# Four of the gathered half rows added by TensorE, and two tail half rows gathered while block B's matrix is made

## The chip, the cores and the metric

The kernel runs on one core of a Trainium2 chip. The metric is the device time of one execution in microseconds; lower is better. Three executions of the kernel before took 3427.1, 3434.25 and 3434.84 us.

## The reference

The model is a two-layer encoder trunk over 256 tokens of 2048 channels. Layer 0 mixes with a convolution module, layer 1 with stick-breaking attention; both end in a PEER channel mixer, which is where the change lies:

```
q = (x @ w_q).reshape(tokens, 8 heads, 2, 128);  sc = q . sub_keys
top 16 of each half -> 256 candidates -> the best 16: experts, gates = softmax
h    = einsum("thkd,td->thk", u_tab[experts], x)
coef = gates * gelu(h)
out  = einsum("thk,thkd->td", coef, v_tab[experts])
x    = layer_norm(ALPHA * x + out)
```

So each token picks 128 of 16384 experts, and its output is the sum of 128 rows of `v_tab` (2048 numbers each), each times its own coefficient. All of it is in float32.

## The kernel before

Tokens lie on the 128 partitions, in two blocks: block A is tokens 0 to 127 (`tb` = 0), block B the rest (`tb` = 1). Slot n // 2 of block n % 2 is "tile n", so there are 256 tiles (`TILES`) in a layer.

The sum over V is split by columns. The **first halves** (columns 0 to 1023) are gathered: tile n is an indirect DMA issued by POOL (GpSimd) that fetches for each token the first half of one expert's row, 128 x 1024 float32, 512 KB. VectorE (DVE) multiplies it by the tile's column of `coef` and adds it to the block's sum in PSUM (`add`, line 1651; banks 0 and 1 for A, 4 and 5 for B). The **second halves** are a dense product: TensorE (PE) multiplies, for each of 128 keys, the tokens' row of a coefficient matrix (`mix[0]` for A in `work`, `mix[1]` for B in `ring`) with 128 x 1024 of V that SyncE's queue streams into `all_v` and, for the last four, `last_v` (`weigh`, line 924).

The **ring** has six tiles (`add_tile`, `G_RING` = 6), four in `work` and two in `more_add`. POOL issues the gather of tile n + 6 when the add of tile n has counted `g_used` up. `g_used` is one counter for both sides and goes up in the order of n.

**The coefficient matrix of block B** is made in 16 rounds (`ROUNDS`), after the last dot products with U have given `coef` (`weights(1)`). In each round DVE makes four sets of masks (`mask_round`, line 1671), ACT (ScalarE) weighs sets 0 and 1 (`weigh_set`, line 1234), POOL weighs sets 2 and 3 (line 610), PE multiplies each set (`mix_round`, line 856), and ACT copies the product from PSUM to `mix[1]` (`take_round`, line 1157). There is one buffer for each set, so a mask of round r + 1 waits until PE has used that set in round r. Ahead of the rounds PE places ALPHA times x in the four banks of the first halves (`residual`, line 718, four matmuls, `x_scaled`), and behind them in the banks of the second halves. In the first ten rounds (`FIRST_ADDS`) DVE adds one gathered tile behind its masks, tile r in round r, and POOL issues the gather of tile 6 + r behind its weighing. Rounds 10 to 15 have neither. Then the dense stream starts, and DVE and POOL go through tiles 10 to 243.

**The tail** is the last 12 tiles (`TAIL`), six of each block. They are gathered into the room of `mix[0]`, so POOL waits until the dense product is done (`d_used`) and then issues the six of block A and after them the six of block B (line 639). ACT makes six diagonal matrices from A's coefficients (line 1256), and PE adds A's six tiles by multiplying each with its diagonal (line 941). DVE first takes the statistics of the second halves (line 1759), then adds B's six tiles, and then normalises block A and block B. In layer 0 SyncE's queue starts loading the K weights when the tail tile 7 has landed.

The order of each engine's work is written out by hand: each engine runs its own program in order, and semaphores tie them.

## Time and profile before

| | us |
|---|---|
| three runs | 3427.1, 3434.25, 3434.84 (median 3434.25) |
| the profiled execution's own time | 3431.66 |
| its span in the trace | 3429.1 |
| PE, DVE, POOL, ACT busy | 2907.3, 2493.9, 1625.5, 816.9 |
| block B's matrix, layer 0: first PE round to first dense matmul | 1128.07 to 1185.89 |
| the same in layer 1 | 2876.29 to 2934.11 |
| dense product of layer 1, from there to its last matmul's end | 3383.9 |

The trace counts from the span's start. A timeline row gives the start, the time covered, the engine, the line of kernel.py, what is written and read, and in brackets how long the engine had been idle before it and what ended the idle time. Several equal instructions in a row are one line with xN. The two layers run the same code for the PEER mixer, and the rows of one stand for both unless the text says otherwise.

### The profile page before, as it was taken

The numbers are of one execution on the slowest core, as the hardware profiler recorded it, in microseconds if no ns is written. First come the engines' busy times: TensorE is split into PE (matmuls) and PEld (weight loads), VectorE is DVE, ScalarE is ACT, GpSimd is POOL, SyncE is SP. The second block draws the span as 40 slices with busy tenths as digits, with TensorE's granted clock in tenths as the row PEclk, the third lists the DMA queues.
The fourth block names the chain that finished last, engine by engine and source line by source line (L and its number), as shares of the span: only waits on it lengthen the run. The fifth ranks groups of instructions, "written<-read, shape, count | busy, mean of one in ns | idle before, by whom it ended". The sixth has DMA issues, their size and how long they took to land.

```text
span 3429.1 us, 46010 instructions
## 1 busy us (share of the span) xinstructions
PE 2907.3 (85%) x15235; PEld 2233.8 (65%) x15235; DVE 2493.9 (73%) x3594; ACT 816.9 (24%) x1236; POOL 1625.5 (47%) x1373
## 2 busy tenths in 40 slices
PE   8999886667777799999799998967767777999995
PEld 7887876667777544444598977866667776444442
DVE  6995699787888866666643645888878888766666
ACT  1015322223433400000233533321224334100000
POOL 0000576776766544444300002867776775544443
PEclk9999998888989999999899999988888899999998
DMA  7434369999999599999754434499999997899998
GB/s 249 147 123 172 123 262 422 422 422 418 408 421 422 180 410 409 408 409 410 257 204 166 146 136 142 159 417 422 422 421 392 422 422 284 322 410 406 409 409 320
DMA packets 293886, 1108.01 MB, mean 323 GB/s; under 512 B 21972, under 2 KB 120852, under 8 KB 220692
## 3 DMA queue, kind: packets, MB, share of 16 engines
q0 software_dynamic: 147456, 805.37, 58.0%
q1 hardware_dynamic: 146324, 301.26, 24.4%
q8 instruction: 62, 1.02, 0.1%
q14 instruction: 44, 0.36, 0.0%
HBM read 1104.45 MB, written 2.10 MB: 323 GB/s over the span
## 4 chain that ended last, share of the span: by engine, by line
DMA 21%; PE 14%; DVE 7%; issue 5%; POOL 4%; ACT 1%; DVEq 0%; POOLq 0%; another core or an unknown queue 0%; ACTq 0%
DMA ring<-in_peer_u,index_now 10%; DMA more_add<-in_peer_v,index_add 8%; PE ps L679 7%; PE ps L701 5%; DVE ps L1651 2%; POOL ring L536 2%; DVE ring L1605 2%; DMA work<-in_peer_v,index_add 1%; POOL w_lo L520 1%; PE ps L881 1%; DVE hot_set L1671 1%; ACT w_hi L1028 1%; DVE ps L1469 0%; DMA work<-in_peer_v,index_v 0%; PE ps L718 0%
## 5 line engine op out<-in xcount | busy, mean ns | idle before, releaser
L536 POOL DMA_INDIRECT ring<-in_peer_u,index_now x508 | 862.4, 1698 | 360.6 <-DVE ring L1605 157.5
L1605 DVE SCALAR_TENSOR_TENSOR ring<-ring,x_tok 128x2048 f32<-128x2048 f32 x382 | 872.0, 2292 | 196.2 <-DMA ring<-in_peer_u,index_now 183.8
L924 PE MATMUL ps<-all_v,mix 128*128 128x512 f32 x1984 | 851.8, 592 | 0.0
L924 PEld LDWEIGHTS ps<-all_v,mix 128*128 128x128 f32 x1984 | 377.0, 190 | 474.5 <-issue 474.3
L1651 DVE SCALAR_TENSOR_TENSOR ps<-work,coef,ps 128x1024 f32<-128x1024 f32 x340 | 437.4, 1289 | 240.9 <-DMA work<-in_peer_v,index_add 219.5
L520 POOL TENSOR_TENSOR w_lo<-ring,w_hi 128x512 fp32r<-128x512 f32 x136 | 179.3, 1354 | 851.6 <-ACT w_hi L1028 833.2
L887 PE MATMUL ps<-x_dot,work 128*128 128x128 f32 x4096 | 515.8, 287 | 73.2 <-ACT work L1182 42.2
L887 PEld LDWEIGHTS ps<-x_dot,work 128*128 128x128 f32 x4096 | 494.3, 201 | 101.1 <-ACT work L1182 78.3
L881 PE MATMUL ps<-ident,ring 128*128 128x128 f32 x2016 | 310.2, 320 | 171.3 <-DMA ring<-in_peer_u,index_now 166.5
L626 POOL DMA_INDIRECT work<-in_peer_v,index_add x288 | 272.1, 945 | 297.4 <-DVE ps L1651 224.1
L1182 ACT ACTIVATE work<-ps 128x1024 f32<-128x1024 f32 x256 | 253.2, 1024 | 659.4 <-PE ps L881 652.9
L881 PEld LDWEIGHTS ps<-ident,ring 128*128 128x128 f32 x2016 | 283.8, 168 | 185.4 <-issue 100.8
L1399 DVE TENSOR_TENSOR w_lo<-ring,w_hi 128x2048 fp32r<-128x2048 f32 x78 | 178.8, 2293 | 255.1 <-ACT w_hi L1028 255.1
L679 PE MATMUL ps<-x_hi,w_hi 128*128 128x256 f32 x1024 | 296.3, 289 | 19.8 <-POOL w_lo L520 13.1
L679 PE MATMUL ps<-x_hi,w_lo 128*128 128x256 f32 x1024 | 292.2, 285 | 0.0
L679 PE MATMUL ps<-x_lo,w_hi 128*128 128x256 f32 x1024 | 292.2, 285 | 0.0
L1651 DVE SCALAR_TENSOR_TENSOR ps<-more_add,coef,ps 128x1024 f32<-128x1024 f32 x160 | 205.8, 1289 | 108.0 <-DMA more_add<-in_peer_v,index_add 98.9
L1028 ACT ACTIVATE w_hi<-ring 128x2048 fp32r<-128x2048 f32 x112 | 214.0, 1913 | 222.8 <-PE ps L701 157.8
L742 PE MATMUL ps<-x_chan,ring 128*128 128x256 f32 x1024 | 221.6, 379 | 0.8 <-ACT x_chan L1012 0.8
L1256 ACT ACTIVATE work<-ident,coef 128x128 f32<-128x128 f32 x12 | 3.7, 390 | 907.0 <-issue 453.6
L626 POOL DMA_INDIRECT more_add<-in_peer_v,index_add x144 | 135.1, 938 | 168.8 <-DVE ps L1651 130.8
L679 PEld LDWEIGHTS ps<-x_hi,w_hi 128*128 128x128 f32 x1024 | 199.1, 194 | 23.7 <-issue 18.7
(193 smaller groups left out, 3419.1 us busy)
## 6 DMA issues: line engine op xcount, KB each, us to landing
all_v<-in_peer_v SPq DMA_DIRECT2D x248, 512.0 KB
ring<-in_conv_w_in SPq DMA_DIRECT2D x16, 2048.0 KB, 8.8
ring<-in_peer_w_q SPq DMA_DIRECT2D x16, 2048.0 KB, 9.1
ring<-in_attn_w_kv SPq DMA_DIRECT2D x16, 2048.0 KB, 8.9
ring<-in_conv_w_out SPq DMA_DIRECT2D x8, 2048.0 KB, 7.7
ring<-in_attn_w_q SPq DMA_DIRECT2D x8, 2048.0 KB, 8.3
ring<-in_attn_w_o SPq DMA_DIRECT2D x8, 2048.0 KB, 7.6
ring<-in_peer_u,index_now POOLq DMA_INDIRECT x508
```

The lines of the kernel that those rows point to most:

```text
L520: last = pool.tensor_tensor(out=half_as(w_lo, u)[:, part] if whole else half_as(w_lo, u)[:, part[1], :], in0=raw_half(u)[:, part] if whole ...
L536: pool.indirect_dma_start(tile, None, u_tab, bass.IndirectOffsetOnAxis(ap=index_now[:, half, s:s + 1], axis=0)).then_inc(landed_in, 16)
L626: pool.indirect_dma_start(add_tile(k), None, v_tab, bass.IndirectOffsetOnAxis(ap=index_add[:, half, k % TB, k // TB:k // TB + 1], axis=0)) ...
L679: mm = pe.matmul(ps[:, j, 0:S], w, xx, start=(k == 0 and t == 0), stop=(k == KC - 1 and t == 2))
L742: mm = pe.matmul(ps[:, bank, kind * S:(kind + 1) * S], panel_chan(panel_now)[:, k, (bank % 2) * P:(bank % 2 + 1) * P], x_chan[:, k, :], st ...
L881: mm = pe.transpose(turned_banks(h)[:, c, :], (first_tile if opening else u_tile)(s)[:, k * P:(k + 1) * P], ident[:, :])
L887: mm = pe.matmul(ps[:, 2 + e, 0:P], u_chan[:, h, c, :], x_dot[:, h * (KC // 2) + c, :], start=(h == 0 and c == 0), stop=(h == 1 and c == K ...
L924: mm = pe.matmul(ps[:, dense_bank(tb, q), :], mix[tb][:, row, :], tile[:, q * 512 - HALF:(q + 1) * 512 - HALF], start=False, stop=True, sk ...
L1028: act.activation(half_as(w_hi, u), raw_half(u), ACT.Copy).then_inc(w_rounded, 1)
L1182: act.activation(u_chan[:, h, :, :], turned_banks(h), ACT.Copy).then_inc(u_taken, 1)
L1605: dve.scalar_tensor_tensor(out=tile, in0=tile, scalar=1.0, in1=x_tok[:, tb, :], op0=ALU.mult, op1=ALU.mult, accum_out=coef[:, tb, slot]).t ...
L1651: dve.scalar_tensor_tensor(out=add_sum(tb), in0=tile, scalar=coef[:, tb, slot], in1=add_sum(tb), op0=ALU.mult, op1=ALU.add).then_inc(g_use ...
```

## The change

Four things are done, in each layer.

1. Tiles 0 to 3 are no longer added by DVE. ACT makes four diagonal matrices from their coefficients (in a room shared with `taps`), ahead of its first weighing, and PE adds each tile with two matmuls of 128 x 512, ahead of the first round. DVE's `ring_add` runs for rounds 4 to 9 only, and DVE no longer waits for `x_scaled` behind the first masks. Tile 4's add waits for all four of PE's.
2. The tail tiles 10 (block A) and 11 (block B) get the first halves of `x_tok` as their room, which are free once `x_scaled` has been counted. POOL issues these two gathers in round 10, behind that round's weighing.
3. The tail behind the dense product has ten gathers in place of 12: A's 0, 2, 4, 6, 8, then B's 1, 3, 5, 7, 9. PE begins with tile 10, DVE with tile 11.
4. In layer 0 SyncE's queue waits for tail tile 5, the third of block B behind the dense product, in place of 7, the fourth.

```
@@ -36,7 +36,9 @@
 SETS = 4
 PAIR = 2
 FIRST_ADDS = 10
+PE_ADDS = 4
 TAIL = 12
+TAIL_ORDER = ((10, 0, 2, 4, 6, 8), (11, 1, 3, 5, 7, 9))
 OPEN_GATHERS = 24
 DOUBLE = 2
 OPEN_TILES = 2
...
@@ -71,6 +73,7 @@
     HALF = D // 2
     TILES = TB * SLOTS
     ADDS = TILES - TAIL // TB
+    TILE_USES = [-(-(TILES - TAIL - k) // G_RING) for k in range(G_RING)]
     BATCHES = P // BATCH
     ROUNDS = P // (SETS * PAIR)
     LOOP_ADDS = (TILES - TAIL) // G_RING // 2 * 2 * G_RING
...
@@ -131,7 +134,9 @@
         NB_IN = 2 * KC
         vec_at = nc.sbuf_base
         vec = sb("vec", [P, NB_IN + 3 * KC])
-        taps = sb("taps", [P, W * KC])
+        taps_room = sb("taps_room", [P, PE_ADDS * P])
+        taps = taps_room[:, 0:W * KC]
+        add_diag = taps_room[:, :].rearrange("p (n c) -> p n c", c=P)
         stats = sb("stats", [P, TB, Q, 6])
         mv = sb("mv", [P, TB, 2])
         lnv = sb("lnv", [P, TB, 3])
...
@@ -257,6 +262,7 @@
         tail_row = [sem(f"tail_row{i}") for i in range(TAIL)]
         tail_diag, tail_sum = sem("tail_diag"), sem("tail_sum")
         dense_stats = sem("dense_stats")
+        diag_made = sem("diag_made")
         gelu_done, coef_done = sem("gelu_done"), sem("coef_done")
         slot_ready, slot_taken = sem("slot_ready"), sem("slot_taken")
         hot_made, hot_ready = sem("hot_made"), sem("hot_ready")
...
@@ -351,6 +357,8 @@
 
         def tail_tile(j):
 
+            if j >= TAIL - TB:
+                return x_tok[:, j - (TAIL - TB), 0:HALF]
             return work[:, j * HALF:(j + 1) * HALF]
 
         def tail_weight(j):
...
@@ -467,7 +475,7 @@
             load_v(0)
 
             sp.wait_ge(d_used, D_RING + NKEY)
-            sp.wait_ge(tail_row[TAIL - 5], 16)
+            sp.wait_ge(tail_row[TAIL_ORDER[1][3]], 16)
             for p in range(PANELS):
                 load_split(attn_w_kv, P_K + p, p)
             load_rows(2)
...
@@ -598,6 +606,13 @@
                         add_tile(n % G_RING), None, v_tab,
                         bass.IndirectOffsetOnAxis(ap=index_v[:, n % TB, n // TB:n // TB + 1], axis=0)).then_inc(g_row[n % G_RING], 16)
 
+                def gather_tail(j):
+
+                    n = TILES - TAIL + j
+                    pool.indirect_dma_start(
+                        tail_tile(j), None, v_tab,
+                        bass.IndirectOffsetOnAxis(ap=index_v[:, n % TB, n // TB:n // TB + 1], axis=0)).then_inc(tail_row[j], 16)
+
                 for n in range(G_RING):
                     if n == 2:
                         pool.wait_ge(h_steps, 2 + 2 * NT * GROUPS * TB * (layer + 1))
...
@@ -612,6 +627,11 @@
                                            op=ALU.mult).then_inc(set_weighed_pool, 1)
                     if r < FIRST_ADDS:
                         gather_add(G_RING + r)
+                    if r == FIRST_ADDS:
+                        pool.wait_ge(x_scaled, (layer + 1) * TB)
+                        pool.wait_ge(u_used, ND + (layer + 1) * TB * GROUPS * ND)
+                        for tb in range(TB):
+                            gather_tail(TAIL_ORDER[tb][0])
                 for n in range(G_RING + FIRST_ADDS, OPEN_GATHERS):
                     gather_add(n)
 
...
@@ -634,11 +654,9 @@
                 for n in range(LOOP_ADDS, TILES - TAIL):
                     gather_add(n)
                 pool.wait_ge(d_used, D_RING + (layer + 1) * NKEY)
-                for j in (*range(0, TAIL, TB), *range(1, TAIL, TB)):
-                    n = TILES - TAIL + j
-                    pool.indirect_dma_start(
-                        tail_tile(j), None, v_tab,
-                        bass.IndirectOffsetOnAxis(ap=index_v[:, n % TB, n // TB:n // TB + 1], axis=0)).then_inc(tail_row[j], 16)
+                for tb in range(TB):
+                    for j in TAIL_ORDER[tb][1:]:
+                        gather_tail(j)
                 if layer == 0:
                     pool.wait_ge(w_split, U_K)
                     for u in range(2):
...
@@ -909,6 +927,13 @@
                     for q in range(Q // 2):
                         mm = residual(tb, q)
                     mm.then_inc(x_scaled, 1)
+                for n in range(PE_ADDS):
+                    pe.wait_ge(diag_made, layer * PE_ADDS + n + 1)
+                    pe.wait_ge(g_row[n], (layer * TILE_USES[n] + 1) * 16)
+                    for q in range(Q // 2):
+                        mm = pe.matmul(ps[:, Q * (n % TB) + q, :], add_diag[:, n, :], add_tile(n)[:, q * 512:(q + 1) * 512],
+                                       start=False, stop=True, skip_group_check=True)
+                    mm.then_inc(g_used, 1)
                 with pe.Fori(0, ROUNDS) as i:
                     mix_round(i)
 
...
@@ -934,8 +959,8 @@
                     pe.wait_ge(v_last[k % 2], (2 * layer + k // 2 + 1) * 16)
                     mm = weigh(full * D_RING + k, last_v[:, k % 2, :]).then_inc(d_used, 1)
                 pe.wait_ge(g_used, G_RING + layer * ADDS + TILES - TAIL)
-                for j in range(0, TAIL, TB):
-                    pe.wait_ge(tail_diag, layer * (TAIL // TB) + j // TB + 1)
+                for m, j in enumerate(TAIL_ORDER[0]):
+                    pe.wait_ge(tail_diag, layer * (TAIL // TB) + m + 1)
                     pe.wait_ge(tail_row[j], (layer + 1) * 16)
                     for q in range(Q // 2):
                         mm = pe.matmul(ps[:, q, :], tail_weight(j), tail_tile(j)[:, q * 512:(q + 1) * 512],
...
@@ -1225,6 +1250,10 @@
 
                 gelu_of(1)
                 take_coef(1)
+                act.wait_ge(coef_done, (layer + 1) * TB)
+                for n in range(PE_ADDS):
+                    act.activation(add_diag[:, n, :], ident[:, :], ACT.Copy,
+                                   scale=coef[:, n % TB, n // TB:n // TB + 1]).then_inc(diag_made, 1)
                 act.wait_ge(slot_taken, layer * TB + 2)
 
                 def weigh_set(i, m):
...
@@ -1251,7 +1280,7 @@
                     take_round(i, 1)
 
                 act.wait_ge(d_used, D_RING + (layer + 1) * NKEY)
-                for j in range(0, TAIL, TB):
+                for j in TAIL_ORDER[0]:
                     slot = (TILES - TAIL + j) // TB
                     act.activation(tail_weight(j), ident[:, :], ACT.Copy, scale=coef[:, 0, slot:slot + 1]).then_inc(tail_diag, 1)
                 norm(2 * layer + 1, 0)
...
@@ -1728,20 +1757,17 @@
                 dve.wait_ge(iota_copied, layer + 1)
                 mask_round(0)
 
-                uses = [-(-(TILES - TAIL - k) // G_RING) for k in range(G_RING)]
+                uses = TILE_USES
 
                 def ring_add(n):
 
                     k = n % G_RING
-                    add(g_row[k], add_tile(k), n % TB, ((layer * uses[k] + n // G_RING + 1) * 16, G_RING + layer * ADDS + n - 1),
+                    add(g_row[k], add_tile(k), n % TB, ((layer * uses[k] + n // G_RING + 1) * 16, G_RING + layer * ADDS + (n if n == PE_ADDS else n - 1)),
                         slice(n // TB, n // TB + 1))
 
-                for n in range(ROUNDS):
-                    if n:
-                        mask_round(n)
-                    else:
-                        dve.wait_ge(x_scaled, (layer + 1) * TB)
-                    if n < FIRST_ADDS:
+                for n in range(1, ROUNDS):
+                    mask_round(n)
+                    if PE_ADDS <= n < FIRST_ADDS:
                         ring_add(n)
                 turns = (TILES - TAIL - FIRST_ADDS) // G_RING - 1
                 with dve.Fori(0, turns) as i:
...
@@ -1757,9 +1783,9 @@
                 for tb in range(TB):
                     for q in range(Q // 2, Q):
                         dve.bn_stats(stats[:, tb, q, :], ps[:, Q * tb + q, :]).then_inc(dense_stats, 1)
-                for j in range(1, TAIL, TB):
+                for m, j in enumerate(TAIL_ORDER[1]):
                     n = TILES - TAIL + j
-                    add(tail_row[j], tail_tile(j), 1, ((layer + 1) * 16, G_RING + layer * ADDS + TILES - TAIL + j // TB),
+                    add(tail_row[j], tail_tile(j), 1, ((layer + 1) * 16, G_RING + layer * ADDS + TILES - TAIL + m),
                         slice(n // TB, n // TB + 1))
                 norm(2 * layer + 1, 0, lambda q: mixer_sum(0, q))
                 if layer == 0:
```

## Rows read from the trace of the kernel before

**Rows 1.** The profile page, costliest groups: line, engine, operation, count, busy, mean ns, idle.

```profile
...
L924 PE MATMUL ps<-all_v,mix 128*128 128x512 f32 x1984 | 851.8, 592 | 0.0
```

**Rows 2.** Windows: engine busy us (count), granted clock, DMA share, GB/s.

```profile
...
1123.00:1126.00 3.00, 3.00 (x5) 1.37 (x5) 2.06 (x4) 1.56 (x5) 2.38 (x4) 0.50 0.88 276
1126.00:1129.00 3.00, 3.00 (x14) 1.69 (x13) 0.73 (x1) 0.00 (x0) 1.17 (x2) 0.96 0.95 329
...
2873.00:2877.00 4.00, 4.00 (x16) 2.09 (x15) 2.47 (x5) 1.56 (x5) 3.37 (x5) 1.00 0.92 297
2890.00:2930.00 40.00, 27.74 (x192) 23.23 (x192) 37.45 (x54) 27.13 (x71) 21.12 (x31) 1.00 0.31 92
2934.00:3360.00 426.00, 426.00 (x994) 188.63 (x993) 267.61 (x208) 0.00 (x0) 202.86 (x243) 1.00 1.03 407
...
3396.00:3412.00 16.00, 12.21 (x24) 5.11 (x24) 10.21 (x12) 0.00 (x0) 6.07 (x7) 0.89 0.83 332
```

**Rows 3.** Timeline of PE, layer 1's block B: start, us, work, idle before and releaser.

```profile
...
2872.86 3.60 PE L718 MATMUL ps<-x_tok,alpha_ident 128*128 128x512 f32 x8
2876.29 1.95 PE L856 MATMUL ps<-hot_set 128*128 128x128 f32 x16
2879.36 0.71 PE L856 MATMUL ps<-hot_set 128*128 128x128 f32 x4 [1.12 <-ACT hot_set L1234]
...
2911.59 0.71 PE L856 MATMUL ps<-hot_set 128*128 128x128 f32 x4 [0.99 <-ACT hot_set L1234]
...
2914.73 0.71 PE L856 MATMUL ps<-hot_set 128*128 128x128 f32 x4 [0.55 <-ACT hot_set L1234]
2915.72 1.60 PE L856 MATMUL ps<-hot_set 128*128 128x128 f32 x12 [0.28 <-ACT hot_set L1234]
...
2934.11 26.34 PE L924 MATMUL ps<-all_v,mix 128*128 128x512 f32 x61
```

**Rows 4.** Timeline of PE, layer 0's block B.

```profile
...
1123.02 5.22 PE L718 MATMUL ps<-x_tok,alpha_ident 128*128 128x512 f32 x8
1128.07 1.95 PE L856 MATMUL ps<-hot_set 128*128 128x128 f32 x16
```

**Rows 5.** Timeline of DVE, layer 1's block B.

```profile
...
2876.49 1.29 DVE L1651 SCALAR_TENSOR_TENSOR ps<-work,coef,ps 128x1024 f32<-128x1024 f32 x1 [1.53 <-PE ps L718]
2877.69 2.48 DVE L1671 TENSOR_TENSOR hot_set<-ps,by_slot 128x512 f32<-128x512 f32 x4
2880.08 1.28 DVE L1651 SCALAR_TENSOR_TENSOR ps<-work,coef,ps 128x1024 f32<-128x1024 f32 x1
...
2927.69 2.47 DVE L1651 SCALAR_TENSOR_TENSOR ps<-more_add,coef,ps 128x1024 f32<-128x1024 f32 x2
```

**Rows 6.** Timeline of ACT, layer 1's block B.

```profile
...
2873.44 1.28 ACT L1234 ACTIVATE hot_set<-hot_set,by_slot 128x128 f32<-128x128 f32 x4
```

**Rows 7.** Timeline of ACT, end of layer 1.

```profile
...
3383.92 1.87 ACT L1256 ACTIVATE work<-ident,coef 128x128 f32<-128x128 f32 x6 [453.39 <-PE ps L924]
```

**Rows 8.** Timeline of POOL, layer 1's block B.

```profile
...
2872.43 0.95 POOL L597 DMA_INDIRECT work<-in_peer_v,index_v  x1 [0.31 <-issue]
...
2911.89 1.21 POOL L610 TENSOR_TENSOR hot_set<-hot_set,by_slot 128x256 f32<-128x256 f32 x2 [0.62 <-DVE hot_set L1671]
2914.70 1.21 POOL L610 TENSOR_TENSOR hot_set<-hot_set,by_slot 128x256 f32<-128x256 f32 x2 [1.60 <-DVE hot_set L1671]
```

**Rows 9.** Timeline of PE, end of layer 1.

```profile
...
3374.49 9.39 PE L924 MATMUL ps<-last_v,mix 128*128 128x512 f32 x16 [7.62 <-DMA last_v<-in_peer_v]
```

**Rows 10.** Timeline of POOL, end of layer 1; six of block A, six of B.

```profile
...
3388.05 0.94 POOL L597 DMA_INDIRECT work<-in_peer_v,index_v  x1 [0.30 <-issue]
3389.30 0.94 POOL L639 DMA_INDIRECT work<-in_peer_v,index_v  x1 [0.30 <-issue]
...
3396.75 0.94 POOL L639 DMA_INDIRECT work<-in_peer_v,index_v  x1 [0.30 <-issue]
...
3402.96 0.94 POOL L639 DMA_INDIRECT work<-in_peer_v,index_v  x1 [0.30 <-issue]
```

**Rows 11.** Timeline of DVE, end of layer 1.

```profile
...
3395.98 2.48 DVE L1759 BATCH_NORM_STATS2 stats<-ps 128x6 f32<-128x512 f32 x4
3403.73 8.25 DVE L1651 SCALAR_TENSOR_TENSOR ps<-work,coef,ps 128x1024 f32<-128x1024 f32 x6 [5.27 <-DMA work<-in_peer_v,index_v]
3411.90 1.29 DVE L1456 BATCH_NORM_STATS2 stats<-ps 128x6 f32<-128x512 f32 x2
```

More of the change, by code:

```diff
@@ L38 @@
 FIRST_ADDS = 10
+PE_ADDS = 4
 TAIL = 12
+TAIL_ORDER = ((10, 0, 2, 4, 6, 8), (11, 1, 3, 5, 7, 9))
 OPEN_GATHERS = 24
@@ L73, in build @@
     ADDS = TILES - TAIL // TB
+    TILE_USES = [-(-(TILES - TAIL - k) // G_RING) for k in range(G_RING)]
     BATCHES = P // BATCH
@@ L133, in build @@
         vec = sb("vec", [P, NB_IN + 3 * KC])
-        taps = sb("taps", [P, W * KC])
+        taps_room = sb("taps_room", [P, PE_ADDS * P])
+        taps = taps_room[:, 0:W * KC]
+        add_diag = taps_room[:, :].rearrange("p (n c) -> p n c", c=P)
         stats = sb("stats", [P, TB, Q, 6])
@@ L352, in tail_tile @@
         def tail_tile(j):
+            if j >= TAIL - TB:
+                return x_tok[:, j - (TAIL - TB), 0:HALF]
             return work[:, j * HALF:(j + 1) * HALF]
@@ L614, in _ @@
                         gather_add(G_RING + r)
+                    if r == FIRST_ADDS:
+                        pool.wait_ge(x_scaled, (layer + 1) * TB)
+                        pool.wait_ge(u_used, ND + (layer + 1) * TB * GROUPS * ND)
+                        for tb in range(TB):
+                            gather_tail(TAIL_ORDER[tb][0])
                 for n in range(G_RING + FIRST_ADDS, OPEN_GATHERS):
@@ L636, in _ @@
                 pool.wait_ge(d_used, D_RING + (layer + 1) * NKEY)
-                for j in (*range(0, TAIL, TB), *range(1, TAIL, TB)):
-                    n = TILES - TAIL + j
-                    pool.indirect_dma_start(
-                        tail_tile(j), None, v_tab,
-                        bass.IndirectOffsetOnAxis(ap=index_v[:, n % TB, n // TB:n // TB + 1], axis=0)).then_inc(tail_row[j], 16)
+                for tb in range(TB):
+                    for j in TAIL_ORDER[tb][1:]:
+                        gather_tail(j)
                 if layer == 0:
@@ L911, in peer @@
                     mm.then_inc(x_scaled, 1)
+                for n in range(PE_ADDS):
+                    pe.wait_ge(diag_made, layer * PE_ADDS + n + 1)
+                    pe.wait_ge(g_row[n], (layer * TILE_USES[n] + 1) * 16)
+                    for q in range(Q // 2):
+                        mm = pe.matmul(ps[:, Q * (n % TB) + q, :], add_diag[:, n, :], add_tile(n)[:, q * 512:(q + 1) * 512],
+                                       start=False, stop=True, skip_group_check=True)
+                    mm.then_inc(g_used, 1)
                 with pe.Fori(0, ROUNDS) as i:
@@ L936, in peer @@
                 pe.wait_ge(g_used, G_RING + layer * ADDS + TILES - TAIL)
-                for j in range(0, TAIL, TB):
-                    pe.wait_ge(tail_diag, layer * (TAIL // TB) + j // TB + 1)
+                for m, j in enumerate(TAIL_ORDER[0]):
+                    pe.wait_ge(tail_diag, layer * (TAIL // TB) + m + 1)
                     pe.wait_ge(tail_row[j], (layer + 1) * 16)
@@ L1039, in _ @@
             act.wait_ge(vec_t, 2)
-            act.activation(taps[:, :], ps[:, 7, 0:W * KC], ACT.Copy).then_inc(vec_taken, 1)
+            act.activation(taps, ps[:, 7, 0:W * KC], ACT.Copy).then_inc(vec_taken, 1)
             act.wait_ge(vec_taken, 2)
@@ L1227, in peer @@
                 take_coef(1)
+                act.wait_ge(coef_done, (layer + 1) * TB)
+                for n in range(PE_ADDS):
+                    act.activation(add_diag[:, n, :], ident[:, :], ACT.Copy,
+                                   scale=coef[:, n % TB, n // TB:n // TB + 1]).then_inc(diag_made, 1)
                 act.wait_ge(slot_taken, layer * TB + 2)
@@ L1253, in peer @@
                 act.wait_ge(d_used, D_RING + (layer + 1) * NKEY)
-                for j in range(0, TAIL, TB):
+                for j in TAIL_ORDER[0]:
                     slot = (TILES - TAIL + j) // TB
@@ L1729, in peer @@
                 mask_round(0)
-                uses = [-(-(TILES - TAIL - k) // G_RING) for k in range(G_RING)]
+                uses = TILE_USES
                 def ring_add(n):
                     k = n % G_RING
-                    add(g_row[k], add_tile(k), n % TB, ((layer * uses[k] + n // G_RING + 1) * 16, G_RING + layer * ADDS + n - 1),
+                    add(g_row[k], add_tile(k), n % TB, ((layer * uses[k] + n // G_RING + 1) * 16, G_RING + layer * ADDS + (n if n == PE_ADDS else n - 1)),
                         slice(n // TB, n // TB + 1))
-                for n in range(ROUNDS):
-                    if n:
-                        mask_round(n)
-                    else:
-                        dve.wait_ge(x_scaled, (layer + 1) * TB)
-                    if n < FIRST_ADDS:
+                for n in range(1, ROUNDS):
+                    mask_round(n)
+                    if PE_ADDS <= n < FIRST_ADDS:
                         ring_add(n)
@@ L1759, in peer @@
                         dve.bn_stats(stats[:, tb, q, :], ps[:, Q * tb + q, :]).then_inc(dense_stats, 1)
-                for j in range(1, TAIL, TB):
+                for m, j in enumerate(TAIL_ORDER[1]):
                     n = TILES - TAIL + j
-                    add(tail_row[j], tail_tile(j), 1, ((layer + 1) * 16, G_RING + layer * ADDS + TILES - TAIL + j // TB),
+                    add(tail_row[j], tail_tile(j), 1, ((layer + 1) * 16, G_RING + layer * ADDS + TILES - TAIL + m),
                         slice(n // TB, n // TB + 1))
```

10 lines of the change are left out of this document (8 added, 2 removed).

## The prediction

> **What bounds the kernel now.** I read first the page's costliest groups, then windows over block B's stage, and then the timelines of the engines there and at the end of a layer. The reader is to see three stretches.
>
> In the rounds that make block B's matrix the transfers are nearly idle: 92 GB/s at a share of 0.31 [rows 2]. A round with a gathered add takes (2911.59 - 2879.36) / 9 = 3.58 us and one without 2914.73 - 2911.59 = 3.14 us; the first is 2879.36 - 2876.29 = 3.07 us [rows 3]. So DVE sets the pace of the rounds with an add, but an add of 1.29 us [rows 5] costs only 0.44 us of time: without it the loop over ACT and PE ends last.
>
> In the dense stretch both PE and the transfers are full: PE is busy 426.0 of 426.0 us at full clock, the DMA share is 1.03 at 407 GB/s [rows 2]. It cannot start before the rounds end (2934.11) [rows 3], and DVE starts tile 10 only behind its last masks, at 2927.69 [rows 5]. Six tiles are then waiting, whatever happened before; so the dense stream and the chain of gathers both begin relative to the end of the rounds, and a delay there moves the whole stretch.
>
> In the tail the chain runs over POOL. The dense product ends at 3383.88 [rows 9], but POOL is still issuing ring gathers, and its first tail gather goes out at 3389.30 and then one each (3402.96 - 3389.30) / 11 = 1.24 us [rows 10]. Block B's first is issued at 3396.75, DVE starts its six adds at 3403.73 having stood for 5.27 us, and they go one after another, (8.25 - 1.29) / 5 = 1.39 us apart [rows 11]. Then come the norms and the end.
>
> **PE's four adds.** How many records is a matmul? The dense product has 248 rows of `all_v` in two layers, four matmuls each, 992, and the page counts 1984 [rows 1]: two records for each float32 matmul. `residual` is four matmuls of the size of the new ones; from its start to the first round's is 2876.29 - 2872.86 = 3.43 us, 0.86 us each [rows 3]. The change puts 4 tiles x 2 = 8 such matmuls between the two, 8 x 0.86 = 6.9 us. PE stood directly against its next work there, with no idle time shown ahead of the first round, so nothing hides them. Bounds: 6.9 us at full clock, which the rows allow no shorter, and twice that, 13.7 us, at the half clock. In layer 0 `residual` took 1128.07 - 1123.02 = 5.05 us [rows 4]; the window 1123 to 1126 has the clock at 0.50 and the one from 1126 at 0.96 [rows 2]. The clock had come back before the place where the adds start, so I take 6.9 us in both layers.
>
> The Trainium skill ("TensorE: Matmul & The Clock Gate", "What's actually happening") has it that the slower clock is the default after idling and that sustained activity releases it. By that rule the added matmuls, which follow `residual` with no gap, run at 2.4 GHz. The trace agrees, with 0.50 and then 0.96.
>
> What the adds wait for: tile 3's gather is issued at 2872.43 [rows 8] and PE needs it at 2876.29 + 3 x 1.72 = 2881.4, 9.0 us later. The loaded tail takes 3403.73 - 3396.75 = 6.98 us from issue to DVE's start [rows 10, 11], so it has landed: 0, with 1 us as the upper end. The diagonals: ACT made six in 1.87 us [rows 7], so four take 1.25 us ahead of its first weighing (2873.44) [rows 6], ready by about 2874.7. The weighing behind them ends 1.3 us later than 2874.72, at 2876.0, and PE now asks for it at 2883.2. Both are hidden by PE; without that cover they would cost at most 1.3 us. POOL's weighing of sets 2 and 3 is hidden likewise. Queued behind PE's new waits are all rounds, and ACT, DVE and POOL wait for those; the next masks wait until PE has used the first sets, so DVE now stands for about 7 us.
>
> **DVE's four adds removed.** Rounds 1 to 3 fall from 3.58 to 3.14 us: 3 x 0.44 = 1.3 us. Round 0 was 3.07 us although PE had all four sets ready; without the add DVE writes the next mask as soon as PE has used the set, and then ACT's copy and two weighings are in line: I estimate 2.6 us, 0.5 less, between 0 and 0.9. Together 1.8 us, bounds 1.3 and 2.2. The six adds of rounds 4 to 9 keep their 3.58 us. Tile 4's add waits for PE's four, which end ahead of the first round: 0. DVE's wait for `x_scaled` (1.53 us) [rows 5] goes, and what is late in its place is PE's first round.
>
> **Two gathers in round 10.** POOL ends its weighing at 2911.89 + 1.21 = 2913.10 [rows 8]. Two issues at 1.25 us (3389.30 - 3388.05) [rows 10] end at 2915.6; the next weighing began at 2914.70. It is 0.9 us late. Its first product was ready at about 2915.3, and PE reaches set 2 a third through the 1.60 us that start at 2915.72, at 2916.25 [rows 3, 8]. So the delay is just covered: 0.2 us, bounds 0 and 0.9. Rounds 11 to 15 have no gathers, and POOL catches up. The 1 MB itself moves where the share is 0.31: 0.
>
> **The tail.** Block A has one gather fewer ahead of block B's first, which is issued 1.24 us earlier. DVE adds tile 11 in the 5.27 us in which it stood [rows 11], so five adds follow in place of six, 1.39 us less. Together -2.6 us. Lower bound -1.24 alone if a late landing spaces the adds; upper -3.0. PE's tail, with one tile at hand, is no later than before and DVE's adds still end last. In layer 0 the K weights start as much earlier, and they lay under the norms.
>
> **Sum.** Rounds: +6.9 - 1.8 + 0.2 = +5.3 us a layer. Tail: -2.6 us. Net +2.7 us a layer, +5.3 for both. The profiled execution took 3431.66 us (span 3429.1 and 2.6 around it), so 3437.0 us. That is 2.75 above the median of the three runs (3434.25) and would be 3439.6 on its level; I stay with the profile's own time.
>
> **Rivals.** First, *the clock*: the adds, or the rounds displaced by 5 us, fall into a stretch at 1.2 GHz. Each layer in which the eight adds run so pays 6.9 us more: 3443.9 with one, 3450.8 with both, and from one layer on the result is slower than the bound of 0.3%. For: layer 0 is at 0.50 just ahead [rows 2]. Against: layer 1 is at 1.00 throughout, and the adds lengthen unbroken work. Chance 0.12.
>
> Second, *the tail gives nothing back*: landings, not issues, space the last adds, or the five adds of B are held by a transfer that still arrives as late. Then 3431.66 + 2 x 5.3 = 3442.3 us. For: the share is 0.83 in the last window [rows 2]. Against: the gathers are issued at an even 1.24 us and the adds stand at an even 1.39, more than DVE's own 1.29 by only 0.1. Chance 0.10.
>
> Third, *the dense stretch absorbs the delay*: its end is set by bytes, and the two tiles moved and some slack in the ring let it end where it did. Then only the tail counts, 3431.66 - 2 x 2.6 = 3426.5 us. Against: PE's 426.0 of 426.0 us and its fixed start; for: PE stood 7.62 us for the last loads [rows 9], so PE is not the last word there. Chance 0.11.
>
> Fourth, *PE's adds are covered and the four adds of DVE count in full*, because DVE sets the rounds: 1.2 us each (the next mask at 2877.69 less 2876.49) [rows 5], 4.8 us a layer, and the tail's 2.6, less 0.2: 3431.66 - 14.4 = 3417.3 us, faster. It needs PE idle ahead of the first round, and there is none shown. Chance 0.04.
>
> The same page of the Trainium skill ("Back-to-back issue gap") has an isolated matmul of 512 columns at N / 2.4 + 2.5 = 216 ns. With that price eight adds would be 1.7 us. The fifth rival is the mechanism of one pass per matmul: from rows, its floor is one record of 0.43 us, 8 x 0.43 = 3.4 us and a net of -0.8 us a layer, 3430.1 us. The two records of each matmul speak against it. Chance 0.01.
>
> **How the numbers follow.** The forecast has 0.62; its own range is 3432 to 3442 (+1.0 to +5 us a layer, from the bounds above). A change under 0.3%, about 10.3 us, cannot be told from no change in a measurement of this kernel. Faster by more needs the fourth rival or the third with a low run: 0.06. Slower by more comes from the clock (0.12) and the upper ends of the forecast and of the second rival (0.08): 0.20. The rest, 0.74, lies within. The range 3426 to 3446 takes in the third rival and the clock in one layer.
>
> **What would show it.** In the changed profile: 16 records of a new line of PE, 0.43 us apart, between `residual` and the first round; that first round's start to the dense start 1.6 us shorter than the 57.8 us between 2876.29 and 2934.11; rounds 1 to 3 at 3.14 us; POOL's next weighing 0.9 us late; from the dense start to POOL's first tail gather the same 455.2 us (3389.30 - 2934.11); from there to the first statistics of the norm 2.6 us less than 22.6 (3411.90 - 3389.30). The prediction falls if the adds take less than 5 us or the dense stretch changes its length by more than 2 us.

## The result

The changed kernel took 3436.68 us (median of 16 runs, 3430.16 to 3438.8), the kernel before 3429.25 us on the same footing (16 runs, 3426.9 to 3435.45). The medians are 7.4 us apart. The ratio is 1.002, with an interval of 1.0013 to 1.0026, so the change costs 4.5 to 8.9 us: clearly something, but within the 0.3% that was called no change. The forecast was 3437.0 us and +5.3. The profiled execution of after took 3435.98 us, its span is 3434.1 us (3429.1 before).

So the time was right, but not every step. Measured in the two traces from one event to the next (us, layer 0 / layer 1):

| stretch | before | after | change | forecast |
|---|---|---|---|---|
| PE's adds | 0 | 6.87 / 6.86 | +6.9 | +6.9 |
| first round to dense start | 57.82 / 57.82 | 55.45 / 55.46 | -2.4 | -1.6 |
| dense start to POOL's first tail gather | 452.93 / 455.19 | 455.24 / 457.31 | +2.3 / +2.1 | 0 |
| first tail gather to the norm's statistics | 21.80 / 22.60 | 20.13 / 19.93 | -1.7 / -2.7 | -2.6 |
| block B's `coef` to the norm | 538.25 / 539.62 | 543.40 / 543.57 | +5.2 / +4.0 | +2.7 |

The timeline of PE in the kernel after, first layer 0's block B, then layer 1's (start, us, work, idle before and releaser):

```profile
...
1126.65 7.03 PE L934 MATMUL ps<-work,taps_room 128*128 128x512 f32 x16
1133.52 1.95 PE L874 MATMUL ps<-hot_set 128*128 128x128 f32 x16
...
2874.00 3.60 PE L736 MATMUL ps<-x_tok,alpha_ident 128*128 128x512 f32 x8
2877.44 7.03 PE L934 MATMUL ps<-work,taps_room 128*128 128x512 f32 x16
2884.30 1.95 PE L874 MATMUL ps<-hot_set 128*128 128x128 f32 x16
2886.70 0.71 PE L874 MATMUL ps<-hot_set 128*128 128x128 f32 x4 [0.45 <-ACT hot_set L1263]
...
2889.84 0.71 PE L874 MATMUL ps<-hot_set 128*128 128x128 f32 x4 [0.54 <-ACT hot_set L1263]
...
2902.94 0.71 PE L874 MATMUL ps<-hot_set 128*128 128x128 f32 x4 [0.99 <-ACT hot_set L1263]
...
2920.40 0.71 PE L874 MATMUL ps<-hot_set 128*128 128x128 f32 x4 [0.54 <-ACT hot_set L1263]
2921.39 1.74 PE L874 MATMUL ps<-hot_set 128*128 128x128 f32 x12 [0.28 <-ACT hot_set L1263]
...
2939.76 1.45 PE L949 MATMUL ps<-all_v,mix 128*128 128x512 f32 x3
...
3379.69 9.79 PE L949 MATMUL ps<-last_v,mix 128*128 128x512 f32 x16 [7.17 <-DMA last_v<-in_peer_v]
```

The new line is the one with `taps_room`: 16 records in 2884.30 - 2877.44 = 6.86 us, 0.43 us a record and 0.86 us a matmul, and no idle time ahead of the first round behind it. In the kernel before, `residual` and the first round stood there back to back [rows 3]. Round 0 now takes 2886.70 - 2884.30 = 2.40 us where it took 3.07, round 1 takes 3.14 where it took 3.58. The last load's product still stood for its data, 7.17 us where it stood for 7.62 [rows 9]. It ends at 3389.48, 449.7 us behind the dense start; before that was 3383.88 - 2934.11 = 449.8. PE's own dense stream kept its length.

Windows of the kernel after (engine busy us with counts in the order PE, PEld, DVE, ACT, POOL; granted clock, DMA share, GB/s):

```profile
...
1126.70:1133.50 6.80, 6.80 (x17) 3.00 (x16) 0.00 (x0) 0.00 (x0) 0.98 (x1) 1.00 0.48 163
2890.00:2930.00 40.00, 27.90 (x193) 23.38 (x194) 36.92 (x55) 27.62 (x73) 24.27 (x35) 1.00 0.48 144
2940.00:3360.00 420.00, 420.00 (x980) 185.91 (x979) 264.69 (x206) 0.00 (x0) 200.99 (x240) 1.00 1.03 408
3379.76:3389.76 10.00, 9.72 (x16) 3.88 (x16) 7.42 (x6) 0.24 (x1) 2.97 (x4) 0.73 0.77 308
```

The adds of layer 0 ran at a granted clock of 1.00, as the forecast had it and the rival of the clock did not. Their 16 records in 6.87 us also rule out the rival of one pass per matmul, which had 3.4 us. The dense stream is as full as in [rows 2], 1.03 and 408 GB/s. The last of these windows stands out: share 0.77 in the 10 us that begin 440 us behind the dense start. The window of the kernel before in the same place has 0.98:

```profile
...
3345.00:3355.00 10.00, 10.00 (x24) 4.39 (x24) 5.54 (x5) 0.00 (x0) 5.29 (x7) 1.00 1.01 379
3374.11:3384.11 10.00, 9.39 (x16) 3.82 (x16) 8.24 (x7) 0.19 (x1) 5.58 (x6) 0.75 0.98 367
```

The timeline of POOL in the kernel after, from round 10 of block B, then around the end of the dense stream:

```profile
...
2918.93 0.98 POOL L612 DMA_INDIRECT x_tok<-in_peer_v,index_v  x1
2920.22 0.94 POOL L612 DMA_INDIRECT x_tok<-in_peer_v,index_v  x1 [0.31 <-issue]
2921.18 1.19 POOL L625 TENSOR_TENSOR hot_set<-hot_set,by_slot 128x256 f32<-128x256 f32 x2
2923.51 1.21 POOL L625 TENSOR_TENSOR hot_set<-hot_set,by_slot 128x256 f32<-128x256 f32 x2 [1.14 <-DVE hot_set L1700]
...
3347.79 0.94 POOL L646 DMA_INDIRECT more_add<-in_peer_v,index_add  x1 [1.02 <-DVE ps L1680]
3350.01 0.94 POOL L646 DMA_INDIRECT more_add<-in_peer_v,index_add  x1 [1.27 <-DVE ps L1680]
...
3382.27 0.94 POOL L646 DMA_INDIRECT work<-in_peer_v,index_add  x1 [1.58 <-DVE ps L1680]
3388.35 0.94 POOL L646 DMA_INDIRECT work<-in_peer_v,index_add  x1 [5.14 <-DVE ps L1680]
3389.59 0.94 POOL L646 DMA_INDIRECT more_add<-in_peer_v,index_add  x1 [0.30 <-issue]
...
3397.07 0.94 POOL L612 DMA_INDIRECT work<-in_peer_v,index_v  x1 [0.30 <-issue]
...
3403.29 0.94 POOL L612 DMA_INDIRECT work<-in_peer_v,index_v  x1 [0.30 <-issue]
```

The two gathers into `x_tok` take 2.5 us, the weighing starts right behind them, and the next ones have idle time again ahead of them (1.14 us here, then 1.92). The weighing at 2921.18 is 0.8 us late (0.9 was forecast), and in PE's timeline the next round starts on time all the same: 2920.40 is 3.13 us behind the round before. Delay paid: none. But ahead of the gather at 3388.35, seven ahead of the first tail gather (3397.07), POOL stood for 5.14 us. It is tile 237's. The same stretch of POOL in the kernel before:

```profile
...
3342.23 0.94 POOL L626 DMA_INDIRECT more_add<-in_peer_v,index_add  x1 [1.18 <-DVE ps L1651]
3347.05 0.94 POOL L626 DMA_INDIRECT more_add<-in_peer_v,index_add  x1 [3.89 <-issue]
...
3379.19 0.94 POOL L626 DMA_INDIRECT work<-in_peer_v,index_add  x1 [1.66 <-DVE ps L1651]
3380.51 0.94 POOL L626 DMA_INDIRECT work<-in_peer_v,index_add  x1 [0.39 <-issue]
```

There the gather of tile 237 (3380.51) follows the one before it by 1.32 us. POOL's own long stall is at tile 221 (3347.05), 3.89 us, in a place where the changed kernel has 1.27 us (3350.01). The add of DVE that frees the buffer for tile 221, that of tile 215, is this one:

```profile
...
3342.33 1.29 DVE L1651 SCALAR_TENSOR_TENSOR ps<-more_add,coef,ps 128x1024 f32<-128x1024 f32 x1 [0.91 <-DMA more_add<-in_peer_v,index_add]
```

It ended at 3342.33 + 1.29 = 3343.62, and the gather starts 3347.05 - 3343.62 = 3.43 us later.

The timeline of DVE in the kernel after, the start of layer 1's rounds and the end of layer 1:

```profile
...
2884.95 3.19 DVE L1700 TENSOR_TENSOR hot_set<-ps,by_slot 128x512 f32<-128x512 f32 x5 [8.84 <-PE ps L874]
...
3383.63 1.29 DVE L1680 SCALAR_TENSOR_TENSOR ps<-work,coef,ps 128x1024 f32<-128x1024 f32 x1 [2.16 <-DMA work<-in_peer_v,index_add]
...
3387.42 3.76 DVE L1680 SCALAR_TENSOR_TENSOR ps<-work,coef,ps 128x1024 f32<-128x1024 f32 x3
...
3403.74 2.48 DVE L1785 BATCH_NORM_STATS2 stats<-ps 128x6 f32<-128x512 f32 x4
...
3410.23 6.86 DVE L1680 SCALAR_TENSOR_TENSOR ps<-work,coef,ps 128x1024 f32<-128x1024 f32 x5 [2.81 <-DMA work<-in_peer_v,index_v]
3417.00 1.30 DVE L1485 BATCH_NORM_STATS2 stats<-ps 128x6 f32<-128x512 f32 x2
```

DVE idles for 8.84 us, while `residual` ends and PE adds. The add at 3383.63 is tile 231's, counted back from the ring's last tile (243), and frees the buffer for tile 237. It ended at 3384.92, again 3.43 us ahead of the gather (3388.35). So of the 5.14 us of idle time 1.7 are a wait for DVE, and 3.43 lie behind it. At the end there are five adds where there were six [rows 11], (6.86 - 1.29) / 4 = 1.39 us apart, after an idle time of 2.81 us, and the norm's statistics follow. ACT made the four diagonals in 1.27 us (the estimate was 1.25):

```profile
...
2874.38 1.27 ACT L1255 ACTIVATE taps_room<-ident,coef 128x128 f32<-128x128 f32 x4
2875.54 1.27 ACT L1263 ACTIVATE hot_set<-hot_set,by_slot 128x128 f32<-128x128 f32 x4
```

### The profile page after: what moved, and what is told of

The parts are those of the page before. It is cut to its first block, busy times and chain, and to the rows that moved or that the text cites. A ratio compares the mean times of both kernels' runs of the same rounds, so it can differ in the third digit from the quotient of the medians.

```text
span 3434.1 us, 46076 instructions
## 1 busy us (share of the span) xinstructions
PE 2919.5 (85%) x15267; PEld 2236.8 (65%) x15267; DVE 2485.8 (72%) x3586; ACT 816.9 (24%) x1244; POOL 1631.3 (48%) x1373
## 3 DMA queue, kind: packets, MB, share of 16 engines
q8 instruction: 63, 1.03, 0.1%
## 4 chain that ended last, share of the span: by engine, by line
DMA 22%; PE 15%; DVE 5%; issue 4%; POOL 4%; ACT 1%; POOLq 0%; DVEq 0%; ACTq 0%
DMA ring<-in_peer_u,index_now 12%; PE ps L697 7%; DMA work<-in_peer_v,index_add 6%; PE ps L719 5%; DMA more_add<-in_peer_v,index_add 4%; DVE ps L1680 2%; POOL ring L544 2%; POOL w_lo L528 1%; DVE ring L1634 1%; PE ps L899 1%; ACT w_hi L1053 1%; DVE hot_set L1700 0%; DVE ps L1498 0%; PE ps L862 0%; DMA work<-in_peer_v,index_v 0%
## 5 line engine op out<-in xcount | busy, mean ns | idle before, releaser
L1680 DVE SCALAR_TENSOR_TENSOR ps<-work,coef,ps 128x1024 f32<-128x1024 f32 x330 | 424.5, 1289 | 235.5 <-DMA work<-in_peer_v,index_add 221.5
L760 PEld LDWEIGHTS ps<-x_chan,ring 128*128 128x128 f32 x1024 | 194.5, 190 | 27.6 <-ACT x_chan L1037 1.1
```

What stands on the lines that cost most here:

```text
L760: mm = pe.matmul(ps[:, bank, kind * S:(kind + 1) * S], panel_chan(panel_now)[:, k, (bank % 2) * P:(bank % 2 + 1) * P], x_chan[:, k, :], st ...
L1680: dve.scalar_tensor_tensor(out=add_sum(tb), in0=tile, scalar=coef[:, tb, slot], in1=add_sum(tb), op0=ALU.mult, op1=ALU.add).then_inc(g_use ...
```

## The experiments

One question was open: does the tail's gain of 2.6 us a layer exist, and what eats it? "Two gathers moved" means that tiles 10 and 11 of the tail go out in round 10.

**The two halves of the change.** e1_tail_only moves the gathers and gives the first four adds back to DVE; e2_adds_only has PE's adds and leaves the order of the tail.

```
e1:  PE_ADDS = 0                       (the width of taps_room stays 4 * P)
     ...
     for n in range(ROUNDS):
         if n: mask_round(n)
         else: dve.wait_ge(x_scaled, (layer + 1) * TB)
         if n < FIRST_ADDS: ring_add(n)     (tile 4 waits like the others)
e2:  TAIL_ORDER = ((0, 2, 4, 6, 8, 10), (1, 3, 5, 7, 9, 11))
-            if j >= TAIL - TB: return x_tok[...]
-                    if r == FIRST_ADDS: ... gather_tail(...)
     for j in TAIL_ORDER[tb]: gather_tail(j)   (was TAIL_ORDER[tb][1:])
```

> Part 2 to 4 of the change alone (two tail gathers in round 10, tail of ten); DVE adds tiles 0 to 3 as before. Theory A (the price is PE's adds ahead of the first round, 6.9 us a layer, less 2.4 us of shorter rounds; the tail gives 2.2 to 2.7 us a layer back; a stall of POOL of 4 to 5 us that fell on the last ring gathers cost another 2.2 us a layer): the rounds last 57.8 us as before, the tail is 2.2 to 2.7 us shorter, net about -5 us, ratio 0.9985, if no stall of POOL lies in the last ring gathers; with one there, about -0.5 us, ratio 1.000. Theory B (the two moved gathers lengthen the dense stretch themselves, whatever POOL does): dense start to POOL's first tail gather is 455.2 us in layer 0 and 457.3 us in layer 1 here too, with no stall of POOL to account for it, ratio 1.000.

> Part 1 of the change alone (PE's four adds), the tail of 12 as before. Theory A: 6.86 us of new PE work, first round to dense start 55.5 us in place of 57.8, so +4.5 us a layer, +9 us in all, ratio 1.0026; more by up to 4 us only if a stall of POOL falls into the last ring gathers. Theory B: the dense stretch keeps its 452.9 and 455.2 us, since the two gathers are not moved. Theory C (the adds by PE themselves start the gather ring in another phase and lengthen the dense stretch): 455.2 and 457.3 us here, with no stall at the end.

Measured: e1 3429.26 us, ratio 1.0001 (0.9992 to 1.001); e2 3438.23 us, ratio 1.0028 (1.0018 to 1.0038). In e2 PE's adds take 6.87 us and the rounds 55.44, +4.5 us a layer and 9.0 in all, and the measured 9.6 (6.2 to 13.0) agrees. e1 is where the forecast fails: by its terms (-2.6 us for the tail, +0.2 for the two gathers) it would gain 4.8 us, and nothing is measured (-2.7 to +3.4). Its tail is as short as forecast, 20.00 and 19.68 us. The stretch ahead is long, 457.58 and 455.86. The timelines of PE, POOL and DVE in e1:

```profile
...
2932.68 1.88 PE L949 MATMUL ps<-all_v,mix 128*128 128x512 f32 x4
...
3374.29 0.94 POOL L646 DMA_INDIRECT work<-in_peer_v,index_add  x1 [1.91 <-DVE ps L1680]
3379.83 0.94 POOL L646 DMA_INDIRECT work<-in_peer_v,index_add  x1 [4.60 <-issue]
...
3388.54 0.94 POOL L612 DMA_INDIRECT work<-in_peer_v,index_v  x1 [0.30 <-issue]
...
3408.22 1.29 DVE L1485 BATCH_NORM_STATS2 stats<-ps 128x6 f32<-128x512 f32 x2
```

3388.54 - 2932.68 = 455.86, and 3408.22 - 3388.54 = 19.68. The stall is here too, 4.60 us ahead of tile 237 (3379.83). In e2 the stalls are at tile 221 in both layers, as before. So the stall's place goes with the moved gathers, not with PE's adds.

**Is it the place in POOL's program?** Two moved gathers and two waits shift what POOL has run by a few instructions. e3 and e4 put 64 `sem_inc`s of POOL into the changed kernel and into e1, e5 and e6 put 16 and 40 into e1. e7 moves only tile 10's gather.

```
 for n in range(G_RING):
     if n == 2:
+        for _ in range(64):          # e5: 16, e6: 40
+            pool.sem_inc(pool_tick, 1)
         pool.wait_ge(h_steps, ...)
e7:  TAIL_ORDER = ((10, 0, 2, 4, 6, 8), (1, 3, 5, 7, 9, 11))
     if j == TAIL - TB: return x_tok[...]       (was j >= TAIL - TB)
     gather_tail(TAIL_ORDER[0][0])              (was one for each block)
     for j in TAIL_ORDER[tb][1 - tb:]: ...      (was [1:])
```

> The changed kernel with 64 more instructions on POOL in each layer (they count up a semaphore that nobody waits for), put where POOL waits 14 us for the last dot products. Nothing that any engine computes or waits for changes. Theory A: POOL's stalls depend on how much program POOL has gone through, so they move to another tile; if they leave the last ring gathers, dense start to first tail gather goes from 455.2 and 457.3 back to about 453 and 455 us, and the kernel is about 4 us faster than the changed one, ratio 1.001. Theories B and C: the stretch stays at 455.2 and 457.3 us wherever the stall lies, ratio 1.002.

> The tail part alone, with the same 64 instructions on POOL in each layer. Theory A: as the tail part alone but with the stalls at other tiles; whichever of the two has no stall in the last ring gathers is faster, by up to 4 us, and the faster stands at ratio 0.9985. Theory B: both have the same dense stretch and the same time, ratio 1.000.

> The tail part alone with 16 more POOL instructions in each layer, at the same idle place as the 64. Theory A1 (the stall of POOL depends on where its program lies, and 64 instructions kept the phase by chance): both stalls of a layer move to another tile than 129 and 237. Theory A2 (the stall goes by what POOL's gathers have used up, not by its program): they stay at tiles 129 and 237, 10 + 7 gathers ahead of the end.

> The same with 40 instructions. A1: the stalls lie at a third place. A2: tiles 129 and 237 once more. Where the stall leaves the last ring group, dense start to first tail gather is 453 to 455.5 us; where it stays, 455.5 to 458 us.

> Only block A's tail tile 10 is gathered in round 10; block B's 11 stays with the others, so the tail has 11 gathers. The stall was at tile 221 with none moved and at 237 with two moved. A1: it lies anywhere. A2: it lies half way, at about tile 229. The tail from POOL's first gather to the norm's statistics is about 1.2 us shorter than 22.6 us, since one issue of 1.24 us is gone and DVE still adds six tiles one after another.

Measured: e3 3436.85 us, ratio 1.0025 (1.0015 to 1.0036); e4 3428.78 us, ratio 0.9999 (0.999 to 1.0008). One execution each of e5, e6 and e7: 3426.66, 3429.99 and 3430.51 us beside one of before at 3432.94, too few to tell times apart, so they are read by their traces. In all of e3 to e6 the stalls are at tiles 129 and 237, whatever the padding: 16 to 64 more instructions don't move them. e7 has the stall at tile 237 with one gather moved, not half way at 229, its first stretch is as long as with two (455.75 and 457.42), and its tail gives back less (21.26 and 22.44).

**Is it the loop, or the new waits?** e8, e9 and e10 begin the loop of ring gathers at tile 36 instead of 24, in e1, before and after. e11 is e1 without POOL's two waits ahead of the moved gathers; e12 is the kernel before with them.

```
e8, e9, e10:
-OPEN_GATHERS = 24
+OPEN_GATHERS = 36
e11 takes away, e12 adds, at r == FIRST_ADDS:
 pool.wait_ge(x_scaled, (layer + 1) * TB)
 pool.wait_ge(u_used, ND + (layer + 1) * TB * GROUPS * ND)
```

> The tail part alone; POOL's loop over ring gathers begins at tile 36 in place of 24, and tiles 24 to 35 are gathered ahead of it by unrolled code (the same gathers in the same order). In the runs so far the stalls were 108 gathers apart, at tiles 129 and 237, the 106th and 214th gather of the loop. Theory A (the stall is counted from the loop's start, and one in the last ring group costs some 2 us a layer): one stall at tile 141, the next would be at 249, which the loop doesn't reach; dense start to POOL's first tail gather is about 453 us (layer 0) and 455 us (layer 1), and the time is some 4 to 5 us below the kernel before, ratio 0.9987. Theory B (the two early gathers lengthen the dense stretch themselves, and the stall only shows it): the stretch stays at 455.5 and 457.4 us even without a stall at its end, ratio 1.000.

> The kernel before with the loop begun at tile 36. Its stalls were at tiles 113 and 221, the 90th and 198th gather of the loop. Theory A: they move to 125 and 233, and 233 lies in the last two ring groups, so the stretch to the first tail gather is 1 to 2.5 us longer than 452.9 and 455.2 us, ratio 1.001. Theory B: the stretch keeps its length, ratio 1.000.

> The changed kernel with the loop begun at tile 36. Theory A: one stall, at tile 141; rounds +4.5 us and tail -2.2 to -2.7 us a layer stay, the dense stretch is back at about 453 and 455 us, so +4 us in all against the kernel before, ratio 1.001. Theory B: ratio 1.002, as without the edit.

> The tail part alone without POOL's two waits ahead of the moved gathers (for x_scaled and for the last dot products). They are covered there: POOL has already waited for DVE's tenth add, which comes after both. Theory A3 (the two waits, not the moved gathers, shifted POOL's stalls from tiles 113 and 221 to 129 and 237): the stalls are back at 113 and 221, the stretch from dense start to POOL's first tail gather is about 453 and 455 us, and from there to the statistics it is 20 us: ratio 0.9985. Theory B (moving the gathers itself lengthens the stretch to 455.5 and 457.4 us, or moves the stall): stalls at 129 and 237, ratio 0.9996, the mean of the three tail kernels so far.

> The kernel before with only POOL's two waits in round 10, both long fulfilled there; no gather is moved and all 12 stay in the tail. A3: the stalls go to tiles 129 and 237, and the stretch to the first tail gather gets 2 us longer in each layer, ratio 1.0012. B: stalls at 113 and 221, stretches of 453 and 455 us, ratio 1.000.

Measured: e8 3427.53 us, ratio 0.9989 (0.998 to 0.9998); e9 3427.38, 0.9993 (0.9984 to 1.0002); e10 3436.0, 1.0015 (1.0006 to 1.0024); e11 3427.21, 0.9997 (0.9988 to 1.0006); e12 3428.14, 0.9998 (0.9989 to 1.0007). The stalls don't move: tiles 129 and 237 in e8, e10 and e11, tiles 113 and 221 in e9 and e12. Side by side, POOL in e8 and then in e9, around tile 237:

```profile
...
3374.03 0.94 POOL L646 DMA_INDIRECT work<-in_peer_v,index_add  x1 [1.89 <-DVE ps L1680]
3380.19 0.94 POOL L646 DMA_INDIRECT work<-in_peer_v,index_add  x1 [5.22 <-DVE ps L1680]
```

```profile
...
3375.86 0.94 POOL L626 DMA_INDIRECT work<-in_peer_v,index_add  x1 [1.62 <-DVE ps L1651]
3378.39 0.94 POOL L626 DMA_INDIRECT work<-in_peer_v,index_add  x1 [1.60 <-DVE ps L1651]
```

From tile 236 to 237 it takes 3380.19 - 3374.03 = 6.16 us in e8 and 3378.39 - 3375.86 = 2.53 us in e9. So the readings A and A3, which tied the stall's place to the loop's start or to the waits, failed; e11 and e12 came out as reading B had it. In e8 and e10 the stretch stayed long, but so did the stall at its end, so they don't tell whether the one makes the other. What all kernels with the stall at 237 share is that at least one tail gather is issued in the rounds, into the room in `x_tok`, and that block A's tail begins with tile 10.

**Where the gain goes.** All kernels but e7, which makes 13, with two layers each, by when POOL issues a gather (us behind the dense start, mean; 8 layers with no gather moved, 18 with two):

| | tile 220 | tile 221 | tile 228 | tile 236 | tile 237 | first tail gather | first tail gather to norm | dense start to norm |
|---|---|---|---|---|---|---|---|---|
| none moved | 407.1 | 411.6 | 424.5 | 442.5 | 444.7 | 453.9 | 22.7 | 476.6 |
| two moved | 407.7 | 409.6 | 424.9 | 442.1 | 447.6 | 456.3 | 20.0 | 476.3 |

With none moved the stall at tile 221 costs 2.0 us, and seven gathers later nothing of it is left: DVE and the transfers set the pace there, and POOL catches up. With two moved all goes on time until tile 236, and from 236 to 237 takes 5.5 us (5.2 to 6.2 in every one of the 18) in place of 2.2 (1.3 to 2.7). From there POOL issues without a gap to the end, so there is nothing in which to make it up (in all 18, tile 237's gather and the first tail gather are seven even issues apart): the first tail gather goes 2.4 us later, and the 2.7 us that the tail saves come to 0.4. Single layers scatter by about 1.5 us around these means (dense start to norm: 474.3 to 478.5 and 473.9 to 478.2), so that 0.4 is not told from nothing, while the step at tile 237 is.

The size of the stall is the same everywhere. In all 14 kernels and both layers, at both places, the stalled gather starts 3.43 to 3.45 us after the end of the add that frees its buffer; over some 3000 other ring gathers that had to wait for their add the usual figure is 0.8 us, and apart from one gather a layer (1.73 us) none is over 1.4. Its idle time is longer only by what POOL had waited for DVE before. That makes tile 237's gather 2.6 us late (3.43 - 0.8), and without it the mean of 447.6 would be 445.0, beside the 444.7 of the kernels with none moved. This accounts for the whole 2.4 us.

## Why the forecast was right, and where not

- **PE's four adds.** Right to 0.04 us: 6.86 and 6.87 us against 6.9, in both layers, at the granted clock of 1.00, with idle time neither ahead nor behind. Two records a matmul and 0.86 us from `residual` carried it. The Trainium skill's price of an isolated matmul ("TensorE: Matmul & The Clock Gate", "Back-to-back issue gap") would have made these eight 1.7 us; the trace has 6.9.
- **DVE's adds removed.** Right in kind, too small in size: 57.82 to 55.45 is 2.4 us, forecast 1.6 with POOL's term. Rounds 1 to 3 went to 3.14 us as forecast. Round 0 went to 2.40, not 2.6. Round 4, which I had left at 3.58, takes 3.25 (from 2896.10 to 2899.35), likely because the round ahead of it no longer has an add.
- **POOL's two gathers in round 10.** Right in kind: the weighing is late by 0.8 us, and PE covers it. The 0.2 us that the forecast paid was not there.
- **The waits of the new adds and the diagonals.** Hidden, as forecast.
- **The tail.** Right: 2.7 us between the two groups of kernels above. Tile 11's add fills DVE's idle time, and five adds follow.
- **"The dense stretch keeps its length" failed.** This was the step behind the tail's term: I counted the tail from POOL's first tail gather and took that for fixed, 455.2 us behind the dense start. It is 457.3, in layer 0 455.2 against 452.9, beyond the 2 us that the forecast had named as its own end. PE's part of the stretch kept its length (449.7); the chain over POOL did not. What lengthened it is POOL's stall ahead of tile 237, 3.43 us behind DVE's add in place of the usual 0.8; in the kernel before the same stall was 16 gathers earlier and was made up.

Put together, a layer costs 6.9 - 2.4 - 0.4 = +4.1 us by the means, 8.2 in all, against a forecast of 5.3 and a measured 7.4 (4.5 to 8.9). The second rival, that the tail gives nothing back, is thus what happened in sum, though by another way than its own: the adds at the end were spaced as forecast, and its price without the tail was 10.6 us where the rounds now give back 0.8 a layer more. It would have said 3442.3. That 3437.0 came so near the median of 3436.68 is also luck of the base: the profiled execution of before, 3431.66, was 2.4 us above the median of its 16 runs. And two misses partly cancelled: the rounds gave back 0.8 us a layer more than forecast, while the dense stretch took back 2.4. The range named for the forecast alone, 3432 to 3442, also has a slip: +1.0 to +5 us a layer on 3431.66 is 3433.7 to 3441.7; the measured time lies in both. The third rival, a dense stretch that absorbs the delay, has the wrong sign. The fourth, covered adds, fell with e2.

The last line of the table adds up to 9.1 us, more than the 5.0 us between the two spans. The rest lies outside its stretches: layer 0's `coef` came 1.4 us earlier (1120.94 against 1122.37), and from layer 0's norm to layer 1's `coef` it took 1211.66 us before and 1209.09 after. Over the twelve experiments this second stretch goes from 1206.70 to 1209.87, so the kernel before lies above all of them; the mean is 1209.8 for the four kernels with no gather moved and 1208.1 for the nine with two. The stretch holds the load of the K weights, whose wait the change moved (its fourth part). Whether that has a share in the difference, or only scatter, no run here tells.

**What stays open.** Why the stall moves, and what it is. Two of them in a layer are 108 gathers apart in every kernel (tiles 113 and 221, or 129 and 237), with 3.2 to 5.2 us of idle time, part of which the profile puts down to DVE and part to "issue". Padding, the loop's start and the waits don't move them; issuing one tail gather in the rounds does. Counted in gathers, the move is not simply that gather: the stall falls on the 222nd gather of V in a layer with none moved, on the 239th with one and on the 240th with two. The loading of instructions, an obvious suspect, doesn't fit: the trace records the packets of the instruction queues, and around none of the 28 stalls at tiles 221 and 237 is there one within 10 us. The Trainium skill ("Perfetto Trace Analysis", "DMA Instruction — SWDGE (GPSIMD)") has it that the record of such an issue ends when its descriptors are written, not when the data is there. The trace agrees: block B's first tail gather is recorded from 3403.29 for 0.94 us, and DVE adds its data at 3410.23. The stalled gather's own record is 0.94 us long like the others, so the stall lies ahead of that record and is not a wait for its data; what POOL waits for there, no run here shows. Nor was the stall moved by itself with the tail's order kept, so that the 2.4 us are located by the rows, not by an experiment that takes it alone away. The window at the end of the dense stream, 0.77 against 0.98 of the transfers, fits it: with the last `all_v` rows loaded, a stalled POOL leaves the transfers idle, whereas at tile 221 they stay at 1.01. Over the 13 kernels of the table, the 10 us that begin 440 us behind the dense start have a share of 0.89 to 1.02 with none moved and of 0.78 to 0.92 with two.

No variant beats the kernel before by a margin worth having: e8 is at 0.9989 with an interval that ends at 0.9998, and e9, which has no moved gather, is at 0.9993.

## What to carry to other kernels

A gain at the end of a chain counts from an event, and that event has to be shown to stay where it is: here the chain over POOL moved although PE's stream beside it kept its length to 0.1 us. A stall in mid-stream is made up as long as another engine sets the pace behind it, as at tile 221; the same stall at tile 237, behind which POOL issues without a gap to the end, is paid in full. And here four adds taken from DVE, an engine that is only just the bound, gave back 2.4 us of rounds for 6.9 us of PE's time, because PE had no idle time in the place where they went.

## What the runs showed of the hardware

- With nothing to wait for, POOL's indirect gathers of 128 rows follow each other by 1.24 to 1.25 us, of which 0.94 are recorded as busy, in the tail of every kernel here.
- Twice a layer, 108 gathers apart, a gather starts 3.43 to 3.45 us after the add that frees its buffer, where 0.8 us is usual. One tail gather issued in the rounds, ahead of the dense stream, shifts these places by 16 tiles; 16, 40 or 64 further instructions shift them by none.
- A smaller delay of the same kind, 1.73 us, is always on the 72nd gather of V in a layer: tile 71 with none moved, 70 with one, 69 with two. Unlike the large one, it goes by the count of gathers.
- The granted clock stayed at 1.00 through eight float32 matmuls set behind `residual`, in layer 0 too, where it had been at 0.50 a few us ahead in the kernel before [rows 2] and at 0.59 from 1121.5 to 1124.5 in the changed one.
